# One decoder layer on eight cores: the norm vector packed with the first weights, rounding and products of the first chunks reordered, the tail reordered

## The chip, the cores and the metric

The program runs on all 8 NeuronCores of one Trainium2 chip, each with its own TensorE (matrix products), VectorE (DVE in the profile), ScalarE (ACT), GpSimd (POOL) and SyncE (SP, which here only issues transfers and waits). The metric is device time in microseconds (us) of the slowest of the eight cores. Before the change the median of three runs is 274.99 us (274.81 to 291.93).

## The reference, cut to what matters

One layer of a decoder: RMSNorm, one input projection split between an mLSTM head group (4 heads of 128) and a causal pooling group, an output projection, a residual, then RMSNorm, a SwiGLU feed-forward net and the final RMSNorm. It is computed for a prompt of 1024 tokens and for one sample token in each of 8 sequences. All data are fp32.

```
hn = rmsnorm(x, g_mix);  proj = hn @ w_in            # queries, keys, values, gate o, gates i/f, pool input u
h_m = head_rmsnorm(mlstm_chunkwise(q, k, v, i, f)) * o;  p = pooled(u) @ w_pool * pool_scale
x = x + concat(h_m, p) @ w_out
h2 = rmsnorm(x, g_ffn);  x = x + (silu(h2 @ w_gate) * (h2 @ w_up)) @ w_down
y = rmsnorm(x, g_final)                              # 1024 prompt rows, 8 sample rows
```

## The kernel before, in words

Each core owns 128 prompt tokens and one sample token. Since the mLSTM state of a core depends on all tokens before its own, each core also computes keys, values and gates of up to seven earlier tiles of 128 tokens ("history tiles" 0 to 6, padded with zeros on the cores that have fewer, so that all cores do the same work), and last its own tile (7).

**Weights.** The weights come as 512 KB chunks into a ring of 20 slots in SBUF, all issued by SP in one written-out order. Chunks 0 to 7 are the keys' and values' columns of the input projection, one chunk for each 128 input channels (k = 0 to 7), 1032 columns wide. Chunk 0 is the exception: its keys' half (512 columns, tensor `w_keys`) and its values' half (520 columns, `w_values`) are issued by ACT (L643, L644) in two transfers. The norm vector `g_mix` (128 x 8) is a transfer of its own on SP, the second of its queue (L478).

**Rounding in two terms.** TensorE runs these products in fp32r, which is cheaper than fp32 but rounds. So each operand is split: ACT writes the rounded part (`hi`, L620, `kv_hi` = chunk times `g_mix`), DVE the rest (`lo`, L804, `kv_lo`). Chunk 0 is rounded in two parts, keys and values, the other chunks in one. The counters are `w_hi` and `w_lo`. The tokens are split in the same way, by ACT (`first_hi`, `hist_hi`, L632 and L627) and POOL (`first_lo`, `hist_lo`, L552 and L546).

**Products of the history.** `kv_tokens` (L1253 to L1287) makes for each tile j and chunk k nine products: three terms (token hi with weight hi, token lo with weight hi, token hi with weight lo), each over three column parts. Tiles 0 and 1 run together, chunk by chunk, as the chunks arrive. For k = 0 the order is term by term over both tiles, so weight lo is needed only after twelve products; for k = 1 to 7 it is tile by tile, so weight lo of the chunk is needed after six. Tile 2 then needs the PSUM banks of tile 0, so its first product waits for `k_evac` and `v_evac`, the copies by ACT (L641) and DVE (L835) of tile 0. On DVE that copy stands, in the written order, behind the sum of squares of the core's own tokens (L860), which waits for ACT's squares (L664), which wait for the transfer `x_own` (SP, L492).

**Behind the history.** The state, the own tile, the projections, the output product and the feed-forward net follow on TensorE. The feed-forward net runs in 22 steps f: gate and up products (L1204), ACT's sigmoid, DVE's products into `hid` (L1159), split into `hid_hi` (ACT, L775) and `hid_lo` (DVE, L1165), then the down product in fp32r (`down(f)`, L1462). The sample token has no tile: DVE multiplies it through, one pass over each chunk of `w_down` (`sample_part`, L1132).

**Tail.** After the last step DVE transposes the sample's partial sums in blocks of 32 (L1176), sums them over 32 columns (L1178), and TensorE folds the partitions with a 128 x 32 matrix (`sample_sum(1)`, L1476). DVE then computes the mean of the squares of the prompt rows (`y_mean`, L1183) from ACT's squares of the two PSUM banks (L782), ACT takes the root (`y_std`, L786), DVE the reciprocal (`y_rstd`, L1186). ACT scales the first half of the output (`y_first`, L791), DVE the second (`y_second`, L1190); SP stores first the first half, then the second. The sample's own norm goes through ACT (`s_y_sum` L788, `s_y_std` L793), TensorE (L1514) and DVE (L1193, L1195), and ACT issues its store (L796).

The order on each engine is the order of the program; the engines wait for each other by counters only.

## Time and profile before

| | |
|---|---|
| runs (median, lowest, highest) | 274.99, 274.81, 291.93 us |
| profiled execution, its own time | 274.92 us |
| its span, slowest core (core 5) | 273.4 us |
| spans of the eight cores | 271.5 to 273.4 us |
| busy: TensorE, weight loads, DVE, ACT, POOL | 96%, 90%, 53%, 33%, 13% |
| granted TensorE clock, core 5 | 0.997 |
| moved, mean rate | 60.92 MB, 223 GB/s |

The span runs from the first to the last instruction of a core; the 1.5 us between it and the time are around the program. The page is of core 5 unless a row says otherwise. In a timeline row the first number is the start and the second the duration, in us; several like instructions are merged (x3), and the bracket tells the idle time of the engine ahead of it and what ended it.

### The profile page before, as it was taken

To read this page: it belongs to the slowest core of one execution; us is meant where nothing else is said; L and a number is where in the kernel's file an instruction comes from. 1 tells how busy PE (TensorE), PEld (TensorE's weight loads), DVE (VectorE), ACT (ScalarE), POOL (GpSimd) and SP (SyncE) were. 2 spreads that over 40 slices of the span, in tenths; PEclk is the share of its full clock that TensorE was granted. 3 is DMA by queue.
4 is the path that set the end of the run, shared out by engine and by line. 5 is a ranking of instruction groups with operands and counts; after the bars stand their busy time and mean duration, and the time that the engine had idled before them with its cause. 6 is when DMAs were issued, how large, how long until landed. Compare 5 with 4: busy or idle time off the path is not lost.

```text
span 273.4 us, 5424 instructions; the slowest of 8 cores (271.5 to 273.4 us)
## 1 busy us (share of the span) xinstructions
PE 263.3 (96%) x1903; PEld 245.0 (90%) x1903; DVE 143.7 (53%) x266; ACT 89.5 (33%) x174; POOL 36.5 (13%) x38
## 2 busy tenths in 40 slices
PE   7899799999999999999999999999999999999991
PEld 7789699999999879999999999999999999999980
DVE  0347417940412439143762156577676666757575
ACT  3566437130423211000323383422323324242334
POOL 2440335521000007100501200000000000000000
PEclk9999999999999999999999999999999999999998
DMA  6999495300099102999999999999999999995002
GB/s 156 258 304 312 152 307 207 104 2 0 0 282 330 81 2 80 227 324 353 306 329 314 70 107 352 339 335 346 340 331 298 321 343 345 338 343 195 1 2 77
DMA packets 19443, 60.92 MB, mean 223 GB/s; under 512 B 3668, under 2 KB 4184, under 8 KB 19416
## 3 DMA queue, kind: packets, MB, share of 16 engines
q1 hardware_dynamic: 18928, 59.51, 71.0%
q10 hardware_dynamic: 488, 1.06, 1.8%
q8 instruction: 16, 0.26, 0.4%
q14 instruction: 11, 0.09, 0.1%
HBM read 59.44 MB, written 1.12 MB: 222 GB/s over the span
## 4 chain that ended last, share of the span: by engine, by line
PE 91%; DMA 3%; DVE 1%; issue 1%; SPq 1%; ACT 1%; DVEq 0%; ACTq 0%
PE ps L1204 37%; PE ps L1285 31%; PE ps L1462 11%; PE ps L1424 5%; DMA ring<-w_kv 3%; PE ps L1355 2%; SPq L438 1%; DVE kv_lo L804 0%; ACT kv_hi L620 0%; PE ps L1213 0%; PE ps L1374 0%; PE ps L1413 0%; PE ps L1382 0%; PE ps L1362 0%; PE ps L1373 0%
## 5 line engine op out<-in xcount | busy, mean ns | idle before, releaser
L1285 PE MATMUL ps<-kv_hi,xh_mov 128*128 128x512 f32 x336 | 62.7, 321 | 2.5 <-DVE v_hist L835 1.7
L1285 PEld LDWEIGHTS ps<-kv_hi,xh_mov 128*128 128x128 f32 x336 | 51.8, 188 | 8.1 <-issue 3.3
L1204 PEld LDWEIGHTS ps<-xn2n,more 128*128 128x128 f32 x368 | 43.0, 191 | 1.0
L1204 PE MATMUL ps<-xn2n,more 128*128 128x129 f32 x368 | 43.1, 274 | 0.0
L1285 PE MATMUL ps<-kv_lo,xh_mov 128*128 128x512 f32 x168 | 35.6, 321 | 0.4 <-DVE kv_lo L804 0.4
L1285 PEld LDWEIGHTS ps<-kv_lo,xh_mov 128*128 128x128 f32 x168 | 27.7, 188 | 3.3 <-issue 0.8
L1204 PEld LDWEIGHTS ps<-xn2n,ring 128*128 128x128 f32 x240 | 28.0, 191 | 0.6
L1204 PE MATMUL ps<-xn2n,ring 128*128 128x129 f32 x240 | 28.1, 274 | 0.0
L775 ACT ACTIVATE hid_hi<-hid 128x128 fp32r<-128x128 f32 x22 | 6.8, 311 | 55.5 <-DVE hid L1159 50.9
L804 DVE SCALAR_TENSOR_TENSOR kv_lo<-ring,g_mix_c,kv_hi 128x1032 fp32r<-128x1032 f32 (+2 forms) x9 | 10.5, 1174 | 16.6 <-ACT kv_hi L620 16.6
L1121 DVE TENSOR_TENSOR wd_lo<-more,wd_hi 128x1024 fp32r<-128x1024 f32 x12 | 14.7, 1226 | 8.5 <-ACT wd_hi L754 8.5
L546 POOL TENSOR_TENSOR xh_mov<-xh_raw,xh_mov 128x1024 fp32r<-128x1024 f32 (+1 forms) x7 | 15.8, 2263 | 23.9 <-ACT xh_mov L627 23.9
L1121 DVE TENSOR_TENSOR wd_lo<-ring,wd_hi 128x1024 fp32r<-128x1024 f32 x10 | 12.3, 1226 | 8.6 <-ACT wd_hi L754 8.6
L1204 PE MATMUL ps<-hn,ring 128*128 128x129 f32 (+1 forms) x128 | 16.1, 283 | 0.0
L1462 PE MATMUL ps<-wd_hi,hid_hi 128*128 128x512 f32 x44 | 15.7, 433 | 0.0
L1132 DVE SCALAR_TENSOR_TENSOR acc_s<-more,hid,acc_s 128x1024 f32<-128x1024 f32 x12 | 15.4, 1280 | 0.1
L1204 PEld LDWEIGHTS ps<-hn,ring 128*128 128x128 f32 x128 | 15.4, 191 | 0.0
L831 DVE COPY ghist<-ps 128x8 f32<-128x8 f32 x7 | 1.2, 166 | 25.6 <-PE ps L1285 25.6
L1462 PE MATMUL ps<-wd_lo,hid_hi 128*128 128x512 f32 x44 | 13.9, 394 | 0.0
L1462 PE MATMUL ps<-wd_hi,hid_lo 128*128 128x512 f32 x44 | 13.8, 392 | 0.0
L1165 DVE TENSOR_TENSOR hid_lo<-hid,hid_hi 128x128 fp32r<-128x128 f32 x22 | 6.4, 292 | 13.0 <-ACT hid_hi L775 12.3
L641 ACT ACTIVATE k_hist<-ps 128x512 f32<-128x512 f32 x7 | 4.2, 594 | 27.2 <-PE ps L1285 27.2
(260 smaller groups left out, 365.8 us busy)
## 6 DMA issues: line engine op xcount, KB each, us to landing
more<-w_gu SPq DMA_DIRECT2D x24, 512.0 KB, 15.3
ring<-w_gu SPq DMA_DIRECT2D x20, 512.0 KB, 15.2
more<-w_down SPq DMA_DIRECT2D x12, 512.0 KB, 16.1
ring<-w_down SPq DMA_DIRECT2D x10, 512.0 KB, 16.2
ring<-w_quo SPq DMA_DIRECT2D x8, 512.0 KB, 10.1
ring<-w_kv SPq DMA_DIRECT2D x7, 516.0 KB, 10.8
more<-w_out SPq DMA_DIRECT2D x7, 512.0 KB, 7.9
xh_raw<-x_hist SPq DMA_DIRECT2D x5, 512.0 KB, 5.9
```

The lines of the kernel that those rows point to most:

```text
L546: pool.tensor_tensor(xh_mov[j % 3][:, 1, ks], xh_raw[:, j % 3, ks], xh_mov[j % 3][:, 0, ks].bitcast(F32), ALU.subtract).then_inc(xh_lo, 1)
L641: act.activation(k_hist[:, j], ps[:, hist_bank(j), :], ACT.Copy).then_inc(k_evac, 1)
L775: act.activation(hid_hi[:, f % 3, :], hid[:, f % 3, CHUNK], ACT.Copy).then_inc(hid_high, 1)
L804: dve.scalar_tensor_tensor(out=kv_lo[:, j, cols_], in0=raw_chunk(j)[:, cols_], scalar=g_mix_c[:, j:j + 1], in1=kv_hi[:, j, cols_].bitcast( ...
L1121: dve.tensor_tensor(wd_lo[:, f % 3, :], raw_chunk(j_down(f)), wd_hi[:, f % 3, :].bitcast(F32), ALU.subtract)\
L1132: ins = dve.scalar_tensor_tensor(out=acc_s[:], in0=raw_chunk(j_down(f)), scalar=h_s, in1=acc_s[:], op0=ALU.mult, op1=ALU.add)
L1165: dve.tensor_tensor(hid_lo[:, f % 3, :], hid[:, f % 3, CHUNK], hid_hi[:, f % 3, :].bitcast(F32), ALU.subtract)\
L1204: ins = pe.matmul(out, w[:, i, :], mov(k), start=begin and i == 0, stop=end and i == len(ks) - 1)
L1285: ins = pe.matmul(out, tokens(j, x, k), c(w[:, k]), start=first and head, stop=last and w is kv_lo)
L1355: ins = pe.matmul(nv[:, h // 2, h % 2, :], k_hist[:, j, h * P:(h + 1) * P], v_hist[:, j, h, :], start=j == 0, stop=j == HT - 1)
L1424: ins = pe.matmul(ps[:, OUT_BANK[n], 0:N], w[:, k, :], mix[:, k, :], start=begin and k == ks[0], stop=end and k == ks[-1])
L1462: ins = pe.matmul(ps[:, Y_BANK + i, :], h[:, f % 3, :], w[:, f % 3, i * W:(i + 1) * W], start=first, stop=last)
```

## The change

Five edits:

1. `w_keys` becomes 128 x 520: in front of the 512 keys' columns stand the 8 columns of `g_mix`. It is still issued by ACT, as its first transfer, and lands in one tile `first`, of which `g_mix_c` and the ring are now parts. The transfer of `g_mix` on SP and its counter are gone; ACT and DVE wait for `half_in` instead.
2. Chunk 1 is rounded in two parts as chunk 0 was, hi and lo.
3. Tiles 0 and 1 take the first four chunks (not only the first) term by term, and for chunk 2 the first product waits for the tokens' hi only.
4. In the last step f = 21 the sample's pass stands ahead of `hid_lo` on DVE. DVE then sums only 24 of the 32 columns of the transposed sums; TensorE folds the other 8 with one 128 x 32 x 32 fp32 product each, ahead of `sample_sum(1)`.
5. On ACT `s_y_std` moves ahead of `y_first`; SP stores the second half of the output first.

```diff
-    w_keys_d = inp("w_keys", [P, W])
+    w_keys_d = inp("w_keys", [P, KT + W])
-    g_mix_d = inp("g_mix_cols", [P, KT])
-    g_mix_c = place("g_mix_c", [P, KT])
-    ring = place("ring", [P, NRING, KV])
+    first = place("first", [P, KT + NRING * KV])
+    g_mix_c = first[:, 0:KT]
+    ring = first[:, KT:].rearrange("p (i c) -> p i c", i=NRING)
+    s_turned = sq2[:].rearrange("p k t -> p (k t)")[:, 0:D].rearrange("p (b t) -> p b t", t=Q)
...
             load_first(0, 0)
-            sp.dma_start(g_mix_c[:], g_mix_d).then_inc(g_mix_in, 16)
             load_first(1, 0)
...
+            sp.wait_ge(*at("y_second"))
+            store(y_d[:, W:], y_tok[:, W:])
             sp.wait_ge(*at("y_first"))
             store(y_d[:, 0:W], y_tok[:, 0:W])
-            sp.wait_ge(*at("y_second"))
-            store(y_d[:, W:], y_tok[:, W:])
...
-                parts = (slice(0, W), slice(W, KV)) if j == 0 else (slice(0, KV),)
+                parts = (slice(0, W), slice(W, KV)) if j < 2 else (slice(0, KV),)
...
-            act.dma_start(raw_chunk(0)[:, 0:W], w_keys_d).then_inc(half_in, 16)
+            act.dma_start(first[:, 0:KT + W], w_keys_d).then_inc(half_in, 16)
...
-            act.wait_ge(g_mix_in, 16)
             act.wait_ge(half_in, 16)
...
+            act.wait_ge(*at("s_y_ssq"))
+            act.activation(s_part[0:Q, 1:2], ps[0:Q, S_SSQ_BANK, 0:1], ACT.Sqrt, bias=eps[0:Q], scale=1.0 / D)\
+               .then_inc(ev["s_y_std"], 1)
             act.wait_ge(*at("y_gained"))
             act.wait_ge(*at("y_rstd"))
             act.activation(y_tok[:, 0:W], y_tok[:, 0:W], ACT.Copy, scale=y_part[:, 4:5]).then_inc(ev["y_first"], 1)
...
+                if f == FT - 1:
+                    sample_part(f)
                 dve.wait_ge(hid_high, f + 1)
...
-                for i in SAMPLE_IN.get(f, (f,)):
-                    sample_part(i)
+                if f < FT - 1:
+                    for i in SAMPLE_IN.get(f, (f,)):
+                        sample_part(i)
...
-            dve.tensor_reduce(s_sums[:, 1, :], sq2[:].rearrange("p k t -> p (k t)")[:, 0:D].rearrange("p (b t) -> p b t", t=Q), AX.X,
-                              ALU.add).then_inc(ev["s_folded"], 1)
+            dve.tensor_reduce(s_sums[:, 1, :], s_turned[:, :, 0:BY_VECTOR], AX.X, ALU.add).then_inc(ev["s_folded"], 1)
...
-                    if tiles == (0, 1) and k == 0:
+                    if tiles == (0, 1) and k < BY_TERM:
                         order = [(j, x, w) for x, w in terms for j in tiles]
...
+            pe.wait_ge(*at("s_turned"))
+            for t in range(BY_VECTOR, Q):
+                pe.matmul(ps[0:Q, S_BANK, 0:Q], fold, s_turned[:, :, t], start=False, stop=False)
             pe.wait_ge(*at("s_folded"))
             sample_sum(1).then_inc(ev["s_reduced"], 1)
```

`BY_TERM` is 4 and `BY_VECTOR` is 24. The other lines of the diff count the waits on `w_hi`, `w_lo`, `first_hi` and `first_lo` anew to match.

## Rows read from the trace of the kernel before

**Rows 1.** Span and granted clock of the slowest core

```profile
core 5: 273.4 us, clock 0.997
```

**Rows 2.** Timeline of core 5, 24 to 34 us: start, duration, instruction

```profile
29.55 1.17 ACT L664 ACTIVATE sq<-x_own_sb 128x1152 f32<-128x1152 f32 x1 [2.66 <-DMA x_own_sb<-x_own]
30.82 2.15 DVE L860 TENSOR_REDUCE own_rstd<-sq 128x144 f32<-128x1152 f32 x1 [3.61 <-ACT sq L664]
32.95 0.69 DVE L835 COPY v_hist<-ps 128x512 f32<-128x512 f32 x1
33.78 0.47 PE L1285 MATMUL ps<-kv_hi,xh_mov 128*128 128x512 f32 x1 [1.68 <-DVE v_hist L835]
```

**Rows 3.** Timeline of core 2, the same squares and the tail's transposition

```profile
27.30 1.17 ACT L664 ACTIVATE sq<-x_own_sb 128x1152 f32<-128x1152 f32 x1 [1.50 <-DMA x_own_sb<-x_own]
...
263.78 1.25 DVE L1176 STREAM_TRANSPOSE sq<-acc_s 128x1024 f32<-128x1024 f32 x1
```

**Rows 4.** Timeline of core 5, first 16 us

```profile
1.50 0.42 SPq L478 DMA_DIRECT2D g_mix_c<-g_mix_cols  x1
...
13.10 2.44 ACT L620 ACTIVATE kv_hi<-ring,g_mix_c 128x1032 fp32r<-128x1032 f32 x2 [1.19 <-DMA ring<-w_kv]
...
15.80 0.70 PE L1285 MATMUL ps<-kv_lo,xh_mov 128*128 128x512 f32 x3 [0.22 <-DVE kv_lo L804]
```

**Rows 5.** Issues of core 5, 0 to 40 us: KB each, us to landing

```profile
x_own_sb<-x_own SPq DMA_DIRECT2D x1, 576.0 KB, 15.3
...
g_mix_c<-g_mix_cols SPq DMA_DIRECT2D x1, 4.0 KB, 4.9
```

**Rows 6.** SP's queue, core 5, 3 to 4 us: packets, MB, share of 16 engines

```profile
q1 hardware_dynamic: 164, 0.04, 17.7%
```

**Rows 7.** Timeline of core 5, 264 to 268 us

```profile
264.22 0.29 DVE L1165 TENSOR_TENSOR hid_lo<-hid,hid_hi 128x128 fp32r<-128x128 f32 x1 [0.63 <-ACT hid_hi L775]
...
264.43 1.28 DVE L1132 SCALAR_TENSOR_TENSOR acc_s<-ring,hid,acc_s 128x1024 f32<-128x1024 f32 x1
...
265.39 0.25 PE L1476 MATMUL ps<-s_sums,consts_sb 128*32 128x32 f32 x2
...
265.82 1.25 DVE L1176 STREAM_TRANSPOSE sq<-acc_s 128x1024 f32<-128x1024 f32 x1
...
267.16 1.22 DVE L1178 TENSOR_REDUCE s_sums<-sq 128x32 f32<-128x1024 f32 x1
...
267.82 0.20 ACT L782 ACTIVATION_READ_ACCUMULATOR xn2n<-ps 128x1 f32 x1
```

**Rows 8.** Timeline of core 5, 268 us to the end

```profile
268.30 0.14 DVE L1183 TENSOR_SCALAR y_part<-y_part 128x1 f32<-128x1 f32 x1
...
268.53 0.22 PE L1476 MATMUL ps<-s_sums,consts_sb 128*32 128x32 f32 x2 [1.30 <-DVE y_part L1183]
268.59 0.30 ACT L786 ACTIVATE y_part<-y_part 128x1 f32<-128x1 f32 x1 [0.58 <-DVE y_part L1183]
...
269.25 0.72 ACT L791 ACTIVATE y_tok<-y_tok,y_part 128x512 f32<-128x512 f32 x1
...
269.40 0.75 DVE L1190 SCALAR_TENSOR_TENSOR y_tok<-ps,y_part,g_tok 128x512 f32<-128x512 f32 x1 [0.24 <-DVE y_part L1186]
269.88 0.23 ACT L793 ACTIVATE s_part<-ps,eps 32x1 f32<-32x1 f32 x1
270.04 0.82 SPq L474 DMA_DIRECT2D y<-y_tok  x2
...
270.79 0.34 ACTq L796 DMA_DIRECT2D y_s<-s_out  x1
```

**Rows 9.** Issue of the sample's store, core 5: KB, us to landing

```profile
y_s<-s_out ACTq DMA_DIRECT2D x1, 4.0 KB, 2.2
```

**Rows 10.** Chain of work that ended last: start, duration, eight fp32 passes of one column

```profile
104.33 0.79 PE ps L1326 x8
```

**Rows 11.** Same form, core 5: duration in ns, minimum, median, maximum

```profile
L1476 PE MATMUL ps<-s_sums,consts_sb x4: 189/194/217, 265.4 to 268.6; 128*32 128x32 f32 x4
```

More of the change, by code:

```diff
@@ L93 @@
     "act_heads": "k_by_tok w_exp h_squared",
-    "act_roots": "norm_loaded ffn_std sig_loaded roots_loaded y_squared*2 y_std s_y_sum y_first s_y_std",
+    "act_roots": "norm_loaded ffn_std sig_loaded roots_loaded y_squared*2 y_std s_y_sum s_y_std y_first",
     "dve_norm": "wg_scaled own_ssq wg_lo*2 own_rstd own_xn own_hn hist_rstd hist_coef std_out",
@@ L313, in at @@
             return ev[name], step_value[name][nth - 1]
-        g_mix_in, vecs_in, consts_in, x_own_in, wg_in, C_in = (sem(n) for n in ("g_mix_in", "vecs_in", "consts_in", "x_own_in", "wg_in", "C_in"))
+        vecs_in, consts_in, x_own_in, wg_in, C_in = (sem(n) for n in ("vecs_in", "consts_in", "x_own_in", "wg_in", "C_in"))
         xh_in = [sem(f"xh_in{i}") for i in range(3)]
@@ L415, in trunk_program @@
         OWN_BREAKS = (3, 5, 6)
+        BY_TERM = 4
         WV_POOL = (0, 1, 2)
@@ L614, in hi @@
             def hi(j):
-                parts = (slice(0, W), slice(W, KV)) if j == 0 else (slice(0, KV),)
+                parts = (slice(0, W), slice(W, KV)) if j < 2 else (slice(0, KV),)
                 for cols_ in parts:
-                    if cols_ == parts[-1]:
+                    if j or cols_ == parts[-1]:
                         act.wait_ge(*chunk_in(j))
@@ L791, in _ @@
             act.activation(y_tok[:, 0:W], y_tok[:, 0:W], ACT.Copy, scale=y_part[:, 4:5]).then_inc(ev["y_first"], 1)
-            act.wait_ge(*at("s_y_ssq"))
-            act.activation(s_part[0:Q, 1:2], ps[0:Q, S_SSQ_BANK, 0:1], ACT.Sqrt, bias=eps[0:Q], scale=1.0 / D)\
-               .then_inc(ev["s_y_std"], 1)
             act.wait_ge(*at("s_y_out"))
@@ L800, in lo @@
             def lo(j):
-                for i, cols_ in enumerate((slice(0, W), slice(W, KV)) if j == 0 else (slice(0, KV),)):
-                    dve.wait_ge(w_hi, i + 1 if j == 0 else j + 2)
+                for i, cols_ in enumerate((slice(0, W), slice(W, KV)) if j < 2 else (slice(0, KV),)):
+                    dve.wait_ge(w_hi, 2 * j + i + 1 if j < 2 else j + 3)
                     dve.scalar_tensor_tensor(out=kv_lo[:, j, cols_], in0=raw_chunk(j)[:, cols_], scalar=g_mix_c[:, j:j + 1],
@@ L1269, in kv_tokens @@
                             elif j < 2 and k == FIRST_K[1][0]:
-                                pe.wait_ge(*at("first_lo", 2 + j + 1))
+                                pe.wait_ge(*at("first_hi", 2 + j + 1))
                             elif j < 2 and k == REST_K or j >= 2 and first:
                                 pe.wait_ge(xh_lo, j + 1)
-                            if j == 0 and k:
-                                pe.wait_ge(w_hi, k + 2)
+                            if j == 0 and k >= 2:
+                                pe.wait_ge(w_hi, k + 3)
                             if first and j >= 2:
@@ L1277, in kv_tokens @@
                                 pe.wait_ge(v_evac, min(j, HT) - 1)
-                        if j < 2 and k == 0 and x:
-                            pe.wait_ge(*at("first_lo", j + 1))
-                        if j == 0 and k and w is kv_lo:
-                            pe.wait_ge(w_lo, k + 2)
+                        if j < 2 and k in (FIRST_K[0][0], FIRST_K[1][0]) and x:
+                            pe.wait_ge(*at("first_lo", k + j + 1))
+                        if j == 0 and k >= 2 and w is kv_lo:
+                            pe.wait_ge(w_lo, k + 3)
                         for part, (out, c) in enumerate(kv_parts(j)):
-                            if j == 0 and k == 0 and not x and part < 2:
-                                pe.wait_ge(w_lo if w is kv_lo else w_hi, part + 1)
+                            if j == 0 and k < 2 and not x and part < 2:
+                                pe.wait_ge(w_lo if w is kv_lo else w_hi, 2 * k + part + 1)
                             ins = pe.matmul(out, tokens(j, x, k), c(w[:, k]), start=first and head, stop=last and w is kv_lo)
```

12 lines of the change are left out of this document (6 added, 6 removed).

## The prediction

> **What bounds the kernel now.** I read first the list of cores. Core 5 sets the time with a span of 273.4 us at a granted clock of 0.997, that is the 2.4 GHz level almost throughout [rows 1]. The profiled execution took 274.92 us, so 1.5 us lie around the span; it stands 0.07 us below the median of 274.99, and the sum below is made against 274.92. Then the waits of TensorE and the chain of waits: TensorE is busy 96% of the span, and its idle time lies at two ends, in the first 34 us and in the last 7. Between them it has no gap worth naming, so whatever is saved at either end reaches the end in full, and nothing in between matters to this change. The test of that is core 2. It starts its squares of the own tokens 2.25 us ahead of core 5 and its tail's transposition 2.04 us ahead [rows 2, 3, 7]: a head start of 2 us at 30 us is still one of 2 us at 264 us.
>
> The largest single stall on core 5 is 1.68 us, just ahead of history tile 2, at 33.78 us [rows 2]. Its chain runs backwards: the product waits for DVE's copy of tile 0's values (32.95), which stands on DVE behind the sum of squares of the own tokens (30.82, 2.15 us), which waits for ACT's squares (29.55, 1.17 us), which waited 2.66 us for the transfer of `x_own`. That landed 15.3 us after its issue [rows 5]. So on core 5 TensorE's progress over the first chunks does not set when tile 2 begins; the arrival of `x_own` does. On core 2, where it arrives early, the stall is absent.
>
> In the tail the chain on the slowest core is: DVE's sum over the sample's columns ends at 268.38, and only then comes `y_mean` at 268.30 (starts overlap ends by a little), ACT's root at 268.59, `y_first` 269.25, `y_second` 269.40, and last the sample's store, issued at 270.79 [rows 7, 8] and landed 2.2 us later [rows 9]. ACT's second square had been ready since 268.02 [rows 7]. So the prompt's norm waits for the sample's sum, a plain matter of order on DVE.
>
> **The change, part by part. Packed norm vector.** It removes one issue of 0.42 us from SP [rows 4], which moves all SP transfers behind it up by about 0.47 us in issue. On the engines the removed 128 pieces of 32 B cost little: all 164 packets of SP's queue in that microsecond took 17.7% of 16 engines, 2.8 us of engine time, 0.18 us of all sixteen [rows 6]. The vector itself landed 4.9 us after its issue [rows 5], at 6.4 us, and ACT's first rounding waited for it; now it comes with the keys. That makes chunk 0 ready about 2 us earlier. But chunk 2's rounding starts at 13.10, behind its own transfer [rows 4], so TensorE can't start chunk 2 earlier than it does now, whatever chunks 0 and 1 gain, unless the transfer moves. For `x_own` the transfers ahead of it are the same bytes bar 4 KB. The bounds of its shift: earlier by the whole issue slot, 0.5 us, or later by a quarter of the spread that the same work shows between cores, 2.25/4 = 0.55 us, since eight cores read at once and their order can change. I take the engine time saved, 0.18, rounded to 0.15 us earlier, because the queue, not the issue, holds `x_own` for 15.3 us.
>
> Here a rule speaks against the packing. The page "DMA: Bandwidth & Descriptors" of the Trainium skill, section "How a descriptor splits into AXI transactions", says that a piece not starting on a 256 B boundary fetches bytes that it doesn't use. The keys' rows were 2,048 B apart and are now 2,080 B, so seven rows in eight would start off the boundary and cost up to one transaction in nine more; by that, an estimate, the packed transfer takes about 0.1 us more and the sum is 274.4 instead of 274.3. No row here shows the two forms side by side.
>
> **Chunk 1 in two parts.** ACT and DVE pay one instruction more each, under 0.2 us; ACT waits 1.19 us for chunk 2 right behind [rows 4], which covers it. Cost nothing; without that cover it would be 0.2 us, still ahead of 29.55.
>
> **Four chunks term by term.** The same products in another order. At 15.80 TensorE had waited for the low part of chunk 2 (0.22 us by the bracket, 0.4 us as seen by the weight loads); with twelve products ahead of it instead of six, six times 0.16 us of cover is added and the stall is gone. A similar one at chunk 1 goes too. So the history tiles 0 and 1 end some 0.4 us earlier, if chunk 4 arrives in time. On core 5 that only lengthens the stall of 1.68 us in front of tile 2 to about 2.1 us [rows 2]. Worth on the slowest core: nothing. Its cover is `x_own`; on a core like core 2 it is worth at most 0.4.
>
> **Sample's pass ahead of `hid_lo`.** `hid` ends about 263.6, so the pass of 1.28 us runs 263.70 to 264.98, `hid_lo` 264.95 to 265.24, where it stood at 264.22 [rows 7]. Who waits for it: `down(21)` alone, which follows the small product of 265.39, at 265.57. Slack 0.3 us of which nothing is paid. The transposition starts at 265.20 instead of 265.82 and ends at 266.45.
>
> **24 columns on DVE, 8 on TensorE.** The sum took 1.22 us for 1024 elements a partition [rows 7]; with 1.07 us of that proportional (one element per 1.04 ns) 768 take 0.96. It runs 266.54 to 267.50 instead of to 268.38: 0.88 earlier. TensorE has sixteen passes more (fp32 goes in two), which start when its last product is issued, about 267.1: ACT's second square, which needs that product's result, runs before the accumulator's read at 267.82 [rows 7], and lasts 0.6. A pass of the same form lasts 194 ns [rows 11] but two span 0.22 [rows 8], so they follow 0.03 us apart: 0.5 us. The other bound is 0.79/8 = 0.10 a pass, with a 128-wide stationary side [rows 10]: 1.6 us. I take 0.05, near the same form with something for the strided read: 0.8 us, `sample_sum(1)` ends at 268.1 where it ended at 268.75 [rows 8].
>
> **Order on ACT and SP.** `y_mean` can start at 267.45. The root then waits for ACT's own second square, ready 268.02: it starts at 268.10 instead of 268.59 [rows 7, 8], 0.49 earlier. That is the new limit, and DVE's remaining 0.35 us of gain are lost to it. The reciprocal and `y_second` move by the same: 268.90 to 269.65. ACT's `s_y_sum` follows the root at 268.40; from `sample_sum(1)` over TensorE to the end of `s_y_std` it takes 1.05 us, with TensorE at 269.27 and 0.23 for the root itself, so `s_y_std` ends about 269.35 and `y_first` (0.72 us, [rows 8]) runs 269.40 to 270.12. It is 0.15 later than before, but SP now stores the second half first, at 269.72, and the first half at 270.19; before, the later of the two was issued at 270.45. The sample's result is ready 0.5 earlier, 270.21, and ACT, free at 270.12, issues it at 270.29 instead of 270.79 [rows 8]. It landed last before by some 0.7 us over the prompt's stores, judged by issues of 270.45 and 270.79, and still does. Gain of the tail: 0.50 us. Bounds: with passes of 0.10 us `sample_sum(1)` ends at 268.9, `s_y_std` at 269.95, `y_first` at 270.7, and the gain is 0; if ACT's square were no limit it would be 0.86.
>
> **Sum.** 274.92 - 0.50 (tail) - 0.15 (`x_own`) - 0 (terms, two parts) = 274.27, say 274.3 us.
>
> **The rivals.** *The arrival of `x_own` moves up by 1 us or more on the slow cores.* Core 5 would then be like core 2, TensorE alone would set the head, and the 0.4 us of the reordering would count. For it: the 2.25 us spread shows that order among the transfers decides more than bytes do. Against: the bytes ahead are equal and the engines are busy. Time: the stall of 1.68 gone and 0.4 more, less what DVE's copy keeps, some 1.6, and 0.5 of the tail: 272.8 us.
>
> *`x_own` lands later on the slowest core.* Earlier starts on all eight cores at once make them collide over the same weights. Place: the wait of 2.66 us ahead of 29.55 [rows 2]. Price: one for one, as nothing behind it has slack. It decides from 0.5 us on, where the tail's gain is used up; by 0.9 us the time is 275.3. For it: the same spread. Against: 4 KB and one issue less.
>
> *The tail gives nothing*, because the eight small products take 1.6 us: 274.92 - 0.15 = 274.8. For it: the passes of [rows 10]. Against: the pairs of the same form.
>
> *The packing does nothing*, `x_own` exactly as before: 274.4, inside my own range.
>
> **How the numbers follow.** Forecast 60%, own range 273.8 to 274.7; `x_own` much earlier 13%; later 16%; tail gives nothing 11%. The likeliest is 274.3. To leave out no more than 2 in 10 the range runs from 273.4, half-way into the early case, to 275.2, the bound of 0.55 us later with some of the tail lost. A measurement of this kernel can tell about 2% from no change, 5.5 us; no case here comes near it. No case is faster or slower by even 1%; so within 2% 0.97, and 0.01 and 0.02 for what I have not seen, the larger for the slower side as a new stall can have any size and a saving can't exceed the idle time of the two ends.
>
> **What would show it.** Right: the product in front of tile 2 on the slowest core still waits for DVE's `v_hist`, by about 2 us; the low part of chunk 2 no longer has a waiter; the root of the prompt's norm starts 0.1 us behind the end of ACT's second accumulator read, not 0.6; `s_y_std` ahead of `y_first`; sixteen passes in under 1.1 us. Wrong: `x_own` used on core 5 at 28.5 or before, or past 30.1; a gap on TensorE ahead of `down(21)`; a wait of `s_y_sum` for TensorE longer than 0.2 us; a stall at chunk 4, which would say that its transfer and not the order is the limit.

## The result, and the profile after

The changed kernel takes 275.11 us (median of 22 runs, 274.52 at the lowest), the kernel before, measured again beside it, 276.86 us (22 runs, 274.81 at the lowest). The ratio is 0.9955, 95% interval 0.9934 to 0.9977: 1.2 us less, between 0.6 and 1.8. I had forecast 0.65 us less from 274.92. The mechanism of the tail was right; the size was not, in part because work of the head that I had priced at nothing pays, and because the base of three runs was the fast end of a wide spread: executions of the kernel before reach 278 us, and which core is the slowest changes from one to the next. A program on eight cores also runs at times with a die at a lower clock; such runs are left out of every time and mean below, except in round A, where all executions were of that kind.

The list of cores of the kernel after, beside [rows 1]:

```profile
core 0: 273.0 us, clock 0.998
...
core 5: 273.6 us, clock 0.991
...
core 7: 272.5 us, clock 0.994
```

The tail on core 5 (timeline: start, duration, instruction, and in brackets the idle time ahead of it), beside [rows 7, 8]:

```profile
266.28 0.50 PE L1465 MATMUL ps<-wd_hi,hid_hi 128*128 128x512 f32 x1
...
267.22 0.95 DVE L1182 TENSOR_REDUCE s_sums<-sq 128x32 f32<-128x768 f32 x1
...
267.87 1.07 PE L1516 MATMUL ps<-sq,consts_sb 128*32 128x32 f32 x16
...
268.53 0.19 ACT L783 ACTIVATION_READ_ACCUMULATOR xn2n<-ps 128x1 f32 x1
...
268.81 0.30 ACT L787 ACTIVATE y_part<-y_part 128x1 f32<-128x1 f32 x1
...
269.97 0.71 ACT L795 ACTIVATE y_tok<-y_tok,y_part 128x512 f32<-128x512 f32 x1
...
270.44 0.82 SPq L477 DMA_DIRECT2D y<-y_tok  x2
...
270.84 0.39 ACTq L797 DMA_DIRECT2D y_s<-s_out  x1
```

Take times from the first product of `down(21)`. The root of the prompt's norm stands 2.53 us behind it, where it stood 3.02 us behind (265.57 to 268.59): 0.49 us earlier, and it starts 0.09 us behind ACT's accumulator read, as forecast. The sample's store is issued 4.56 us behind it instead of 5.22.

In the head of core 5 the own tokens are used 2.5 us earlier than in the execution before, at 27.03 instead of 29.55 [rows 2], and the stall of 1.68 us ahead of tile 2 is gone from this core; the longest left is 1.0 us, on core 7.

```profile
27.03 1.17 ACT L665 ACTIVATE sq<-x_own_sb 128x1152 f32<-128x1152 f32 x1 [1.23 <-DMA x_own_sb<-x_own]
```

In its place stands a wait that was shorter before, when TensorE stood 0.6 us at most on ACT's `kv_hi` on core 5, and 1.1 us on core 6, where it was longest:

```profile
6.54 0.48 PE L1288 MATMUL ps<-kv_hi,xh_mov 128*128 128x512 f32 x1
8.24 0.73 ACT L622 ACTIVATE kv_hi<-first 128x520 fp32r<-128x520 f32 x1 [2.63 <-DMA first<-w_values]
...
9.12 1.20 PE L1288 MATMUL ps<-kv_hi,xh_mov 128*128 128x260 f32 x3 [2.10 <-ACT kv_hi L622]
```

The packed keys are rounded by 5.6, so TensorE makes one product and then waits 2.10 us for the values' half, whose rounding starts 2.6 us behind. What follows on this core stands in the table by stretches (length, then busy time and count of TensorE, weight loads, DVE, ACT, POOL; the third number from the end is the granted clock):

```profile
6.00:8.00 2.00, 1.02 (x8) 0.70 (x7) 0.47 (x1) 0.00 (x0) 0.00 (x0) 1.00 0.71 200
8.00:10.00 2.00, 0.89 (x3) 0.92 (x4) 0.76 (x1) 1.21 (x3) 0.58 (x1) 0.75 0.87 268
10.00:12.00 2.00, 2.00 (x8) 1.71 (x8) 1.35 (x2) 1.78 (x4) 0.81 (x2) 0.50 1.03 305
12.00:14.00 2.00, 2.00 (x14) 1.82 (x13) 0.07 (x1) 0.39 (x1) 1.37 (x2) 0.90 0.94 294
```

The granted clock falls from 1.00 to 0.50, that is from the 2.4 to the 1.2 GHz level, behind the gap, and comes back at about 12.4 us: eight products between 10 and 12 us, fourteen in the stretch behind. By the last three rows (0.5, 1.0 and 0.2 us) 1.7 us of full clock are gone, and core 5 is the slowest core again.

And there is a gap in the middle, in a place that I had called free of gaps. On core 5, and for 1.5 us on core 0, TensorE stands ahead of the feed-forward step f = 3:

```profile
168.94 0.61 PE L1465 MATMUL ps<-wd_hi,hid_lo 128*128 128x512 f32 x2
170.78 1.91 PE L1207 MATMUL ps<-xn2n,more 128*128 128x129 f32 x15 [1.23 <-DVE hid L1157]
```

The profile names DVE's `hid` as what ended the wait. But step 3 needs only the first `hid`, done at 163.81, and `xn2n`, done at 164.95. It isn't the transfer of the step's gate weights either: SP issues that ahead of the stores discussed below, at 136.93, and it landed 16.3 us later, at 153.3 (issues of core 5, 136 to 137 us):

```profile
more<-w_gu SPq DMA_DIRECT2D x1, 512.0 KB, 16.3
```

What does come late is a packet of 16 KB of the kind `instruction`, from 167.97 to 168.94 (queues of core 5, 167 to 169 us):

```profile
q8 instruction: 1, 0.02, 3.0%
```

Sixteen such packets come in an execution. The last ones before and behind it start at 146.4 and 175.0, so this one has a distance of 21.6 us ahead of it and of 7.0 behind. TensorE has 1,919 products and as many weight loads, some 240 for each of the sixteen, and no other engine has more than a few hundred instructions. So I read them as TensorE's own program being loaded in pieces, and the gap as a wait for the piece that was late. The run `e8_warm` below bears on it; no run changes the loading alone.

The same table by stretches, core 5, ahead of that gap (the last two columns are the busy share of the DMA engines and GB/s):

```profile
146.00:150.00 4.00, 4.00 (x39) 4.00 (x38) 1.07 (x4) 2.42 (x8) 1.04 (x3) 1.00 1.05 329
150.00:154.00 4.00, 4.00 (x38) 4.00 (x37) 0.63 (x3) 1.21 (x4) 1.10 (x3) 1.00 1.67 100
154.00:158.00 4.00, 4.00 (x38) 4.00 (x37) 0.76 (x3) 2.46 (x6) 0.41 (x1) 1.00 1.39 29
158.00:162.00 4.00, 4.00 (x38) 4.00 (x38) 2.76 (x3) 3.87 (x6) 0.00 (x0) 1.00 0.99 57
```

The DMA engines count as fully busy and move 29 GB/s. What they do shows in SP's queue (timeline, then packets of the same core from 150 to 162 us):

```profile
142.84 0.64 SPq L477 DMA_DIRECT2D u_end<-u_fm  x1
...
144.26 0.54 SPq L477 DMA_DIRECT2D buf_s<-ubuf  x1
144.89 4.85 SPq L477 DMA_DIRECT2D n_s<-s_col  x1
```

```profile
DMA packets 1507, 0.74 MB, mean 62 GB/s; under 512 B 1245, under 2 KB 1245, under 8 KB 1507
```

`u_end` and `buf_s` are stores of 512 pieces of 60 B each, `n_s` of 128 pieces of 16 B. They stand in the queue behind both halves of the gate and up weights of step 3 and ahead of everything from that step's down weights on. The kernel before does the same, only without a core that waited in the execution that was profiled (its core 5, 150 to 162 us):

```profile
DMA packets 1461, 0.97 MB, mean 81 GB/s; under 512 B 1131, under 2 KB 1131, under 8 KB 1461
```

### The profile page after: what moved, and what is told of

Its sections match the earlier page's. It is cut to its first block, busy times and chain, and to the rows that moved or that the text cites. A ratio compares the mean times of both kernels' runs of the same rounds, so it can differ in the third digit from the quotient of the medians.

```text
span 273.6 us, 5463 instructions; the slowest of 8 cores (271.5 to 273.6 us)
## 1 busy us (share of the span) xinstructions
PE 264.4 (97%) x1919; PEld 246.7 (90%) x1919; DVE 144.2 (53%) x267; ACT 89.8 (33%) x175; POOL 36.3 (13%) x38
## 3 DMA queue, kind: packets, MB, share of 16 engines
q10 hardware_dynamic: 488, 1.07, 1.9%
## 4 chain that ended last, share of the span: by engine, by line
PE 89%; DVE 2%; DMA 2%; ACT 2%; issue 2%; ACTq 0%; DVEq 0%
PE ps L1288 34%; PE ps L1207 33%; PE ps L1465 10%; PE ps L1427 5%; DMA first<-w_values 2%; PE ps L1358 2%; ACT wd_hi L755 1%; ACT L758 0%; DVE gu L1148 0%; ACT xn2n L783 0%; DVE rstd L1140 0%; PE ps L1216 0%; DVE prod L1150 0%; DVE hid L1157 0%; PE ps L1377 0%
## 5 line engine op out<-in xcount | busy, mean ns | idle before, releaser
L1288 PEld LDWEIGHTS ps<-kv_hi,xh_mov 128*128 128x128 f32 x336 | 52.8, 193 | 7.3 <-issue 2.4
L1288 PE MATMUL ps<-kv_lo,xh_mov 128*128 128x512 f32 x168 | 35.0, 320 | 0.0
L1207 PEld LDWEIGHTS ps<-xn2n,first 128*128 128x128 f32 x240 | 28.0, 191 | 0.6
L1207 PE MATMUL ps<-xn2n,first 128*128 128x129 f32 x240 | 28.1, 274 | 0.0
L805 DVE SCALAR_TENSOR_TENSOR kv_lo<-first,kv_hi 128x1032 fp32r<-128x1032 f32 (+2 forms) x10 | 11.0, 1106 | 15.0 <-ACT kv_hi L622 14.8
L1122 DVE TENSOR_TENSOR wd_lo<-first,wd_hi 128x1024 fp32r<-128x1024 f32 x10 | 12.3, 1226 | 8.2 <-ACT wd_hi L755 8.2
L1207 PE MATMUL ps<-hn,first 128*128 128x129 f32 (+1 forms) x128 | 16.1, 283 | 0.0
L1207 PEld LDWEIGHTS ps<-hn,first 128*128 128x128 f32 x128 | 15.4, 191 | 0.0
```

Of the source, the lines that this page charges most:

```text
L805: dve.scalar_tensor_tensor(out=kv_lo[:, j, cols_], in0=raw_chunk(j)[:, cols_], scalar=g_mix_c[:, j:j + 1], in1=kv_hi[:, j, cols_].bitcast( ...
L1122: dve.tensor_tensor(wd_lo[:, f % 3, :], raw_chunk(j_down(f)), wd_hi[:, f % 3, :].bitcast(F32), ALU.subtract)\
L1207: ins = pe.matmul(out, w[:, i, :], mov(k), start=begin and i == 0, stop=end and i == len(ks) - 1)
L1288: ins = pe.matmul(out, tokens(j, x, k), c(w[:, k]), start=first and head, stop=last and w is kv_lo)
```

## How the experiments were read

The time is that of the slowest of eight cores, and an execution's slowest core lies 0.7 to 1.7 us above its mean over the cores (3.4 in one kernel). The mean over cores and executions is steadier, so beside each time stands the mean span with its standard error, and the mean distance of the slowest core from it. This distinguishes "every core got faster" from "one core no longer falls behind". A to E are the five rounds of experiments, each on one chip with the kernel before beside it; their chips are numbered 3, 0, 3, 4 and 4, so A and C may be one chip, and D and E. Chip A below is that of round A, and so on. Numbers with ± are standard errors, of differences too.

| round, kernel | executions | median us | mean span of a core | slowest above mean |
|---|---|---|---|---|
| first, after | 20 | 275.09 | 272.06 ± 0.05 | 1.68 |
| A, before / e1_tail / e2_head | 11 / 11 / 8 | 291.07 / 290.60 / 290.10 | 283.80 / 283.12 / 283.13, each ± 0.1 | |
| A, e3_pack / e4_terms | 8 / 8 | 290.65 / 290.63 | 283.50 / 283.50, each ± 0.13 | |
| B, before | 26 | 275.16 | 272.36 ± 0.08 | 1.42 |
| B, e5_tail | 11 | 274.28 | 271.74 ± 0.09 | 1.00 |
| B, e6_head | 11 | 274.62 | 271.90 ± 0.09 | 1.05 |
| B, e7_after | 12 | 274.21 | 271.50 ± 0.14 | 1.55 |
| B, e8_warm | 6 | 278.19 | 272.79 ± 0.35 | 3.39 |
| C, before | 25 | 275.67 | 272.88 ± 0.09 | 1.67 |
| C, f1_late_before | 12 | 275.59 | 272.59 ± 0.09 | 1.45 |
| C, f2_late_tail | 11 | 274.61 | 272.10 ± 0.07 | 0.88 |
| C, f3_late_head | 11 | 275.45 | 272.74 ± 0.10 | 1.35 |
| C, f4_late_after | 6 | 273.85 | 271.64 ± 0.04 | 0.80 |
| D, before | 12 | 275.19 | 272.27 ± 0.06 | 1.36 |
| D, g1_pack / g2_terms | 3 / 7 | 273.70 / 273.94 | 271.30 / 271.37, each ± 0.09 | 0.80 / 0.91 |
| D, g3_warm24 / g4_after | 6 / 3 | 273.85 / 273.25 | 271.57 / 271.12, each ± 0.07 | 0.75 / 0.68 |
| E, before | 22 | 295.43 | 292.54 ± 0.08 | 1.41 |
| E, h1_after / h2_late_after | 12 / 11 | 294.43 / 294.38 | 291.76 ± 0.10 / 291.42 ± 0.08 | 1.27 / 1.41 |

## Experiments: the parts of the change alone

`e1_tail` and `e5_tail` are the kernel before with edits 4 and 5; `e2_head` and `e6_head` the changed kernel with these undone, so edits 1 to 3; `e3_pack` is the kernel before with edit 1 alone; `e4_terms` with edits 2 and 3 alone. The core of the difference in each case:

```diff
# e1_tail, e5_tail against before
+        BY_VECTOR = 24
+                if f == FT - 1:
+                    sample_part(f)
# e2_head, e6_head against after: these lines taken out again
# e3_pack against before
-            sp.dma_start(g_mix_c[:], g_mix_d).then_inc(g_mix_in, 16)
+            act.dma_start(first[:, 0:KT + W], w_keys_d).then_inc(half_in, 16)
# e4_terms against before
+        BY_TERM = 4
```

On chip A the granted clock was 0.91 to 0.94 on cores 4 to 7 and 0.95 to 0.97 on the others in all the profiled executions.

e1_tail: 

> The kernel before with only the tail's edits (sample's pass ahead of hid_lo in the last step, 24 columns on DVE and 8 on TensorE, s_y_std ahead of y_first, second half stored first). The whole change took 0.45% off (ratio 0.9955). Theory A (the tail is worth a fixed 0.5 us of every execution, whatever happens in the head): ratio 0.998, and from the start of down(21) to the issue of the sample's store 4.56 us, as in the changed kernel, instead of 5.22. Theory B (the tail is worth all that was measured): ratio 0.9955.

e2_head: 

> The changed kernel with its tail undone, that is, packing, chunk 1 in two parts and four chunks term by term. Theory A (head and tail add up, and the head carries what the tail's 0.5 us do not explain, about 0.7 us): ratio 0.9975. Theory C (the head is worth nothing on the slowest core, as predicted, and the measured 1.25 us are the tail and the spread between executions): ratio 0.9995 to 1.0005. In the trace A wants x_own in use before 28.8 us on all eight cores; C wants one or more cores at 29 us or later.

e3_pack: 

> The kernel before with only the norm vector packed in front of the keys. Theory P (removing the norm vector's transfer moves all later transfers up, and with them x_own on the slow cores): ratio 0.997 to 0.998, the same as head alone, x_own in use by 28.8 us everywhere. Theory O (the order of the products pays, not the transfers): ratio 1.000. Either way TensorE makes its first product at about 6.5 us and then waits 1 to 2 us for the values' half.

e4_terms: 

> The kernel before with chunk 1 rounded in two parts and four chunks term by term, the norm vector still a transfer of its own. Theory P: ratio 1.000, as the slow cores still wait for x_own ahead of tile 2, longer by the 0.4 us that the order saves. Theory O: ratio 0.998. In the trace both want the 0.2 us wait of TensorE for the low part of chunk 2 gone.

Measured: in the mean over cores the tail saves 0.68 us, the head 0.67, the packing alone 0.30, the order alone 0.30, each ± 0.15. There the two halves of the head add up, and the head is worth as much as the tail. At this clock these are no measure of what they are worth at the usual one.

e5_tail: 

> The tail's edits alone once more, as in e1_tail the chip granted a lower clock in every execution (290 us, the kernel before 291). Theory A (the tail is a fixed 0.5 us): ratio 0.998. Theory B (the tail is all of the gain): ratio 0.9955.

e6_head: 

> The head's edits alone once more. Theory A (head and tail add up): ratio 0.9975. Theory C (the head is worth nothing on the slowest core): ratio 0.9995 to 1.0005. Tile 2 starts on the latest core at 33.3 us or before by A, at 33.8 us as in the kernel before by C.

e7_after: 

> The changed kernel itself, beside its halves on the same chip: ratio 0.9955 as measured. If head and tail add up, its ratio is the product of those of e5_tail and e6_head within 0.001.

Measured on chip B against the kernel before: ratios 0.9979 (0.9956 to 1.0002), 0.9981 (0.9954 to 1.0009) and 0.9982 (0.9947 to 1.0018). For the tail that is the number of theory A (0.998); for the head the interval covers both theories. In the mean over cores it is 0.62, 0.46 and 0.86 us less, each ± 0.12 to 0.16: head and tail add up nearly, and theory C, which gave the head nothing, is unlikely. The whole change is no faster in the slowest core than either half (medians 274.21, 274.28 and 274.62), though intervals of 0.6 us and more to either side would hide such a difference, and the distance of that core from the mean is 1.55 instead of 1.0. Its trace has the stall at 168 to 170 us on seven cores, 0.7 to 1.5 us, and on core 7 one of 0.3 and one of 0.8 us at 160.4 and 161.6; `e5_tail` and `e6_head` have none. So it may be that in the slowest core the saving of one half was given back at a wait in the middle.

e8_warm: 

> The changed kernel with 24 instead of 14 warm-up products ahead of the first real one. In the changed kernel TensorE makes one product on the keys at 6.5 us and then idles up to 2.1 us for the values, and on core 5 the clock of the slices behind that gap is below full and the next eleven products take 3.35 us instead of about 1.8. Theory G (that gap costs clock, up to 1.5 us on the core that it hits): history tiles 0 and 1 end 0.3 us earlier on the mean of the cores and 1 us earlier on the worst, ratio to the kernel before 0.993 to 0.995. Theory H (the arrival of chunks 2 and 4 sets the end of tiles 0 and 1 anyway): ratio 0.9955, no different from the changed kernel.

`e8_warm` is the changed kernel with 24 instead of 14 warm-up products (`WARM_UP = 24`). The wait for the values' half is gone from all cores, and the kernel is slower, against both theories: 1.0109 (1.0056 to 1.0162). TensorE stands on five cores in the middle, longest on core 0:

```profile
169.02 1.30 PE L1207 MATMUL ps<-xn,more 128*128 128x129 f32 x6 [3.46 <-issue]
...
174.06 1.17 PE L1207 MATMUL ps<-xn2n,more 128*128 128x129 f32 x9
```

"issue" says that it waited for nothing that the profile shows. This gap lies inside step 2, and step 3 (`xn2n`, 174.06) begins without one. What stays the same is the count: on all five cores 1,163 products stand ahead of the gap, on the two cores of the changed kernel's first trace and on seven of `e7_after` 1,161, though the ten warm-up products more (two passes each) put twenty ahead of every step. A wait that keeps its place in the count of instructions, and not in the program, is not one for weights or for `hid`. In each of these fourteen gaps TensorE goes on 1.4 to 2.0 us behind the end of a 16 KB packet of queue 8. That is how far the traces carry the reading as instruction loading; the two waits of core 7 in `e7_after`, 63 products earlier, have no such packet near them.

## Experiments: the stores of short pieces moved

```diff
             with nc.allow_non_contiguous_dma(reason="a few words per row"):
                 sp.wait_ge(*at("m_scan"))
                 store(m_end_d, m_row[:, P - 1:P])
-                sp.wait_ge(unit_evac, U_O)
-                store(u_end_d, u_fm[:, :, P:P + BUF])
...
-                store(buf_s_d, ubuf[:, :, 1:BUF + 1])
-                sp.wait_ge(*at("s_n"))
-                store(n_s_d, s_col[:, 2, :])
...
             for j in range(J_POOL + NSLOT, NCH):
...
                 load_chunk(j)
+            # the three stores and their waits, here
             sp.wait_ge(*at("y_second"))
```

f1_late_before: 

> The kernel before with one thing moved: the three stores made of short pieces (the last 15 columns of u, the sample's buffer, the sample's norm state; some 1,150 pieces of 16 to 60 bytes) are issued behind the last weight load and not at 145 to 150 us. Theory S (those pieces clog the DMA queue, which is why its rate falls to 30 to 110 GB/s from 150 to 162 us while its engines count as fully busy, and why feed-forward step 3 sometimes waits for its weights at 168 us): the rate between 150 and 162 us is above 250 GB/s, no core waits for more than 0.2 us at 165 to 172 us, and the time is 0.2 to 1.0 us below the kernel before (ratio 0.996 to 0.999). Rival R (the rate falls because the large state stores and eight cores together are limited, or because loads wait for free buffers): the rate stays under 120 GB/s at 150 to 162 us, the ratio is 1.000. Rival L (the pieces only clog a later place): the same hole in the rate behind 225 us, and the last products wait; slower.

f2_late_tail: 

> The reordered tail alone, with the short-piece stores behind the last weight load. Theory S: it differs from the late kernel before by the tail alone, 0.5 us less (ratio to the kernel before 0.994 to 0.997). Rival R: ratio 0.998, as the tail alone showed without the move.

f3_late_head: 

> The change's head alone (packed block, chunk 1 in two parts, four chunks term by term), with the short-piece stores behind the last weight load. Theory S: what the head saves on its slowest core is no longer given back at feed-forward step 3; 0.2 to 0.6 us less than the late kernel before. Rival H (the head's edits are worth nothing, as the values' half is waited for where the low part of chunk 2 was): equal to the late kernel before within 0.2 us.

f4_late_after: 

> The changed kernel whole, with the short-piece stores behind the last weight load. Theory S: the sum of head and tail over the late kernel before, 0.7 to 1.1 us less, and the fastest of the four: about 273.0 us where the kernel before takes 275.0. Rival R: 0.9955 to 0.998 of the kernel before, as the changed kernel itself, with the stall at 168 us on several cores.

Measured: ratios 0.9973 (0.9936 to 1.001), 0.9931 (0.990 to 0.9963), 0.9975 (0.9937 to 1.0013) and 0.990 (0.9849 to 0.9951). Core 5 of `f4_late_after`, the same stretches as above, and its packets from 150 to 162 us:

```profile
150.00:154.00 4.00, 4.00 (x38) 4.00 (x37) 0.81 (x3) 1.30 (x5) 0.87 (x2) 1.00 1.12 232
154.00:158.00 4.00, 4.00 (x38) 4.00 (x37) 0.95 (x2) 2.80 (x6) 0.41 (x1) 1.00 1.03 288
158.00:162.00 4.00, 4.00 (x38) 4.00 (x38) 2.67 (x3) 3.43 (x6) 0.00 (x0) 1.00 0.97 275
```

```profile
DMA packets 943, 3.18 MB, mean 265 GB/s; under 512 B 111, under 2 KB 111, under 8 KB 941
```

Four times the bytes in the same 12 us, and no core of the four kernels waits in the middle. Theory S holds for the rate and for the stall: some 1,130 small packets fewer, and 265 GB/s instead of 62. It fails in its reason for the stall, the weights of step 3, which had landed long before. What moves with the stores is the 16 KB packet of queue 8: it starts between 153.5 and 158.6 us on all cores of the seven profiled kernels with late stores at the usual clock, and between 156.8 and 168.0 us on those of the six with early stores. Rival R falls. Rival L falls too: the pieces are issued from 233 us on and go out between about 245 and 254 us, and no product waits there.

How the pieces slow the queue is not shown. Behind them, from 158 to 162 us on core 5 of the changed kernel, 81 packets, nine of them short, fill 99.5% of the 16 engines' time, 0.8 us each; in `f4_late_after` it is 301 packets at 97%, 0.2 us each. And sent late, when no weights follow, the pieces of that core were out within about 4 us. So most of the lost time is not in the short packets themselves but in the larger ones that go with them and follow them. The Trainium skill's page "DMA: Bandwidth & Descriptors", section "Specifications", puts the least size for full rate at 512 B; the trace agrees in that the rate is low where such packets are (1245 packets under 512 B, 62 GB/s).

What the move is worth: 0.29 us ± 0.12 in the mean over cores of the kernel before. On top of it the tail saves 0.49 ± 0.11, as forecast. The head alone on top of it shows nothing (0.15 more, ± 0.13), against what theory S expected and in favour of rival H; head behind the tail shows 0.46 ± 0.08. I have no reason for this disagreement; both cannot be the head's own worth. The sum, `f4_late_after`, is 1.24 us under the kernel before in the mean and 1.8 in the median, and lies in a narrow band (273.62 to 274.81).

One part of the spread stays. The slowest core of `f1_late_before` (core 5, 274.4 us, clock 0.985) and of `f3_late_head` (core 2, 274.0 us, 0.991) both fell to the lower clock behind a wait for chunk 0. The stretches of the second:

```profile
8.00:10.00 2.00, 0.83 (x3) 0.78 (x4) 0.76 (x1) 1.25 (x3) 0.52 (x1) 0.88 1.02 348
10.00:12.00 2.00, 2.00 (x9) 1.78 (x8) 1.40 (x2) 1.73 (x4) 0.92 (x2) 0.50 0.95 308
12.00:14.00 2.00, 2.00 (x12) 1.81 (x12) 0.03 (x1) 1.03 (x1) 1.31 (x2) 0.77 0.91 226
```

The waits for chunks 0 and 1 ahead of such a fall sum to 1.6 to 2.1 us on a core. A wait of 2.8 us on core 3 of `f3_late_head` and one of 2.1 us on core 4 of `f4_late_after` were followed by none, so the length of the gap alone does not decide. It is not the changed kernel's own either: `f1_late_before` has it without any edit of the head.

## Experiments: the head taken apart, and the warm-up again

All four have the new tail and the late stores. `g1_pack` has edit 1, `g2_terms` edits 2 and 3, `g4_after` all three, and `g3_warm24` all three with `WARM_UP = 24`.

g1_pack: 

> Reordered tail and late short-piece stores as before, and of the head's edits the packed block alone. If the packing is what helps the head: mean span over cores as in the kernel with all of the head. If it only makes a longer wait for the values' half behind chunk 0's keys: 0.2 to 0.5 us above the kernel with all of the head, with the wait for the low part of chunks 1 and 2 (0.2 us each) still there, and a core now and then that drops to the lower clock at 8 to 14 us.

g2_terms: 

> Reordered tail and late short-piece stores, and of the head's edits the two parts of chunk 1 and the term-by-term order of four chunks, without the packing. If the order is what helps: mean span as in the kernel with all of the head, and no wait for the low parts. If it is worth nothing because the arrival of chunk 2 and of the own tokens sets the head: equal to the reordered tail alone, 0.2 to 0.5 us above the kernel with all of the head.

g3_warm24: 

> The changed kernel with late short-piece stores and 24 instead of 14 warm-up products. Theory C (the wait for the values' half followed by the lower clock makes the slowest core of many executions): no wait above 0.5 us behind chunk 0's keys, no core below the upper clock level at 8 to 16 us, slowest core 0.2 to 0.6 us below the same kernel with 14. Rival W (the longer warm-up itself delays the first products, as the kernel with 24 but without the late stores was 2.9 us slower): the stall at 168 us returns on some core or the first history tiles end later, and it is slower than with 14 by 0.5 us or more.

g4_after: 

> The changed kernel with late short-piece stores once more, as the control of the other three on this chip. Both theories: 0.987 to 0.994 of the kernel before; no stall at 165 to 172 us on any core.

Measured: 0.9921 (0.9862 to 0.998), 0.9951 (0.9923 to 0.9979), 0.9945 (0.9924 to 0.9966) and 0.993 (0.9896 to 0.9964). In the mean over cores the packing alone lies 0.18 us above the whole head, the order alone 0.25, each ± 0.12, with three executions for two of the four kernels. So both seem to count, as on chip A, but neither difference is clear of noise. What the packing does can be seen in the starts of ACT's rounding, in the mean over the cores of the five traces of unpacked kernels (before, e5, f1, f2, g2) and of the nine packed ones at the usual clock in the head: the keys' half of chunk 0 starts at 5.6 to 6.2 us unpacked and at 4.7 to 4.9 packed, the values' half at 6.6 to 7.4 and at 7.2 to 7.8, chunk 1 at 9.7 to 10.2 and at 9.3 to 9.7. The keys come a microsecond earlier, the values' half about 0.6 us later, and chunk 1, whose transfer SP issues one slot earlier, about 0.4 us earlier. Whether the packing pays by chunk 1, no run shows alone.

`g3_warm24` answers theory C by half. No wait behind chunk 0's keys, no core below the upper level between 6 and 16 us, and a narrow spread (273.68 to 274.07 in six executions). But in the mean it is 0.45 us ± 0.09 slower than with 14, and its median 0.6 us higher (273.85 and 273.25), which is rival W's number, though the trace has neither of its signs: no stall in the middle, and tile 0 done at 30.4 us in the mean of the six cores that kept the clock there, against 30.6 with 14. The ten extra matrices of ones push the first product on core 5 from 6.5 to 8.9 us. So a fall of the clock goes with single slow cores, and buying it off with a longer warm-up costs at least what it saves. With early stores the same ten products had cost 1.29 us ± 0.37 in the mean over cores and 4.0 in the median (`e8_warm` against `e7_after`): the greater part of that loss was very likely the stall in the middle.

h1_after: 

> The changed kernel exactly as it is. Theory S: stall of 0.7 to 1.5 us at 168 us on one core or more, the slowest core 0.7 to 1.5 us above the kernel with late short-piece stores, the mean over cores 0.2 to 0.5 us above it. Rival R (the difference seen between chips was the chips'): equal to it within 0.2 us in both.

h2_late_after: 

> The changed kernel with late short-piece stores, on the same chip. Theory S: no stall at 168 us on any core, 0.988 to 0.994 of the kernel before, spread of its own times under 1.5 us. Rival R: as the changed kernel.

These two were to put the changed kernel with early and late stores side by side. Chip E granted 0.90 to 0.92 of the full clock on all cores, for the kernel before too. At that clock TensorE comes to step 3 only at 174 to 177 us, when the late packet of queue 8 (164.7 to 167.7) is long there: `h1_after` shows no wait in the middle on any core, and the two medians agree (0.9970 and 0.9966). In the mean the late stores save 0.34 us ± 0.13, as on chip C. Whether the stall costs the slowest core of the changed kernel 0.7 to 1.5 us at the usual clock, side by side on one chip, stays unmeasured; what stands is the comparison over chips, 0.9982 and 0.9955 with the early stores, 0.990 and 0.993 with the late ones.

## Why the prediction was right or wrong

**The tail: right.** Forecast 0.50 us; the root came 0.49 earlier in the trace, and the executions gave 0.62 and 0.49 in the mean over cores where it alone was added (0.68 at the lower clock of chip A; 0.40 and 1.10 on top of the head). The limit was the one named, ACT's own second square. DVE's sum of 24 columns took 0.95 us (0.96 forecast). The sixteen passes took 1.07 us, not 0.8: 0.067 each, between the bounds of 0.05 and 0.10. That cost nothing, since they began at 267.87, 1.6 us behind the first product of `down(21)`, and `sample_sum(1)` was still early enough. The sample's store is issued 0.66 earlier, not 0.50: DVE's reciprocal for the sample, which before waited for ACT's late root, now follows `y_second` at once (270.28), a step that I had not followed through. Of this 0.15 is lost again behind the issue: the span ends 2.76 us after it, where it ended 2.61 after it before. I had said that the sample's store lands last. It landed 2.2 us after its issue before and 1.9 us after it now, 0.4 and 0.9 us ahead of the span's end, so another may decide now; the landing of the prompt's two stores is not in the trace.

**`x_own` 0.15 us earlier: not seen.** ACT's squares start at 28.14 us in the mean of the cores before and at 28.06 after. The largest value fell from 29.55 to 28.69, but it was 28.35 in `e5_tail`, which has the old head, and 29.57 in `f3_late_head`, which has the new one: it moves with the execution, not with the packing. So the two signs that I had put on core 5 came out against me, its use of `x_own` at 27.03 ("at 28.5 or before") and the product ahead of tile 2, which no longer waits there. The rival of an early `x_own` did not follow from it either: by its rows core 5 lost that head start to the lower clock and to the gap ahead of step 3. The alignment rule that I had weighed against the packing would have made the keys' transfer 0.1 us longer; it landed 3.0 to 5.0 us after its issue before and 3.1 to 4.2 after the change, so if the effect is there it is smaller than the spread.

**The terms and the packing at nothing: wrong.** This is the term of the sum that was mis-sized. I had reasoned that the slowest core is core 5, that core 5 waits for `x_own` at tile 2 [rows 2], and that nothing ahead of that counts. But core 5 was the slowest in 7 of 26 executions of the kernel before on chip B, and all others were at times (core 7 once, level with core 1). Only cores 1, 5 and 7 of the profiled execution had that wait (1.5, 1.7 and 1.1 us); they were its three slowest, so the reading was right for that execution and not for the next. For a core like core 2 I had written "at most 0.4" [rows 3], and that is the number that counts: at the usual clock the head saved 0.46 us in two comparisons (`e6_head` against before, `f4_late_after` against `f2_late_tail`), 0.24 in a third and nothing (0.15 more) in a fourth, 0.25 in their mean; with the 0.67 of chip A it is 0.34. Against the 0.15 that I had given the head as a whole that is a small surplus, and the spread of the comparisons is wider than it.

**"It has no gap worth naming": wrong as a reason.** In the profiled execution it had none. But from 150 to 162 us the queue of its core 5 was clogged, at 81 GB/s, and the margin was so thin that the changed kernel waits behind that stretch on two cores in one trace and on eight in another. What I built on it, that whatever is saved ahead reaches the end in full, fails there: a saving in the head is kept only as far as what TensorE waits for at that place, by the traces its own instructions and not its weights, has come. It may be the reason why head and tail together gained no more than each alone on chip B. I had read the waits and not the rate of the queue.

**The wait that took the place: missed.** The stall for the low part of chunk 2 [rows 4] is gone, as said. What was late next was the values' half of chunk 0, on every core, 0.3 to 2.1 us; on core 1 it was also chunk 4, 0.78 us at 20.76, the stall that the prediction had named as a possible one. The prediction had chunk 0 ready about 2 us earlier and useless. Only its keys were earlier, by one microsecond, and the values' half was later; it did not ask what TensorE does between the two.

**The base: wrong.** I set the sum against 274.92 us, near the median of the runs shown, of which one was disturbed. In 22 runs the median is 276.86. The forecast of the time, 274.3, was too low by 0.8, and the effect, 0.65, about half of the 1.2 measured. The sum of the parts by the experiments is 0.6 for the tail and 0.25 to 0.35 for the head, and 0.86 ± 0.16 and 0.78 ± 0.13 for both in the mean over cores on chips B and E. The measured 1.2 us (0.6 to 1.8) is not at odds with that; how much of the rest was a thinner slow tail of single executions is open.

## What to carry to other kernels

Where the time is that of the slowest of eight cores, one profile names a core but not the bound: look at all eight, and count what a saving is worth on the median core too. A stretch in which the DMA engines are fully busy at a tenth of their rate is a debt, even if nothing waits in that execution; stores of a few bytes per piece belong where no load stands behind them. Moving three such stores behind the last weight gave, together with the change, 0.990 and 0.993 of the kernel before where the change alone gave 0.9955 and 0.998, on other chips. And where a profile names a releaser that was done long before, count the instructions ahead of the gap in two variants of the kernel: a gap that keeps its count and changes its place in the program is not a wait for data.

## What the runs showed of the hardware

Some 1,150 pieces of 16 to 60 B, 62 KB in all, put ahead of 512 KB loads: on core 5 the rate falls to 29 to 100 GB/s for 12 us while the busy share reads 1.0 to 1.67, and packets behind them take 0.8 us each instead of 0.2. A share of 1 and more at a low rate is the mark of it. In the kernel before all cores are at 77 to 131 GB/s in that stretch, in the changed kernel at 47 to 74, in `f4_late_after` at 265 to 316. The issue of such a store can hold SP itself: 4.85 us for the 2 KB of `n_s`, where its neighbours took 0.5 us.

Sixteen packets of 16 KB of the kind `instruction` come on one queue in an execution of 273 us with 1,919 products and as many weight loads. In fourteen gaps of 0.2 to 3.5 us in the middle TensorE went on 1.4 to 2.0 us behind the end of such a packet, at a count of 1,161 products, or 1,163 with the longer warm-up.

Waits on TensorE that sum to 1.6 to 2.1 us between 6.5 and 13.5 us can be followed by the 1.2 GHz level for about 3 us (five cores in fourteen traces, each the slowest or second slowest of its execution), and sometimes are not.
